# Forgetting sums by one product and six shuffles, the compressed branch's turn by two transposes, and three moves in the order of the work

**Profiler page.** The page is one execution under the profiler, slowest core; times in us unless marked ns, Lnnn a source line. Parts: engine busy times, 40 slices in busy tenths (PEclk is TensorE's granted clock), DMA queues, the critical chain, the costliest instruction groups (busy, mean ns, idle before and its releaser), DMA issues. The chain is left out here.

```text
span 2404.4 us, 39244 instructions
## 1 busy us (share of the span) xinstructions
PE 2377.6 (99%) x16611; PEld 2169.8 (90%) x16611; DVE 1640.5 (68%) x2188; ACT 1203.3 (50%) x1446; POOL 205.7 (9%) x325
## 2 busy tenths in 40 slices
PE   8999999999999999999999999999999999999998
PEld 6999998898899999899889899889988989988997
DVE  4786888787687697778678664575555556558554
ACT  4445565434434556444443456944444445694443
POOL 2000001000200000200010001210000000121000
PEclk9999999999999999999999999999999999999999
DMA  8895556797887555689588665456656556545653
GB/s 286 291 312 170 172 164 227 265 302 233 286 306 234 167 183 167 235 285 308 182 305 306 208 172 151 141 177 210 205 181 205 191 173 174 156 139 186 211 186 111
DMA packets 371582, 514.59 MB, mean 214 GB/s; under 512 B 23728, under 2 KB 312758, under 8 KB 371408
## 3 DMA queue, kind: packets, MB, share of 16 engines
q1 hardware_dynamic: 344976, 415.80, 53.9%
q0 software_dynamic: 26432, 96.30, 11.8%
HBM read 510.90 MB, written 1.13 MB: 213 GB/s over the span
## 5 line engine op out<-in xcount | busy, mean ns | idle before, releaser
L1139 DVE TENSOR_TENSOR lo<-raw,hi 128x2048 fp32r<-128x2048 f32 x354 | 810.4, 2290 | 446.5 <-ACT hi L744 445.8
L744 ACT ACTIVATE hi<-raw 128x2048 fp32r<-128x2048 f32 (+1 forms) x389 | 742.1, 1913 | 471.3 <-PE ps L1809 190.5
L1809 PE MATMUL ps<-NH,hi 128*128 128x256 f32 x3360 | 951.3, 283 | 2.0 <-DVE arena L1270 2.0
L1809 PE MATMUL ps<-NL,hi 128*128 128x256 f32 x3360 | 942.1, 280 | 0.0
L1809 PE MATMUL ps<-NH,lo 128*128 128x256 f32 x3360 | 940.6, 280 | 0.0
L1809 PEld LDWEIGHTS ps<-NH,hi 128*128 128x128 f32 x3360 | 632.4, 188 | 16.2 <-issue 10.1
L1809 PEld LDWEIGHTS ps<-NL,hi 128*128 128x128 f32 x3360 | 633.2, 188 | 3.0
L1809 PEld LDWEIGHTS ps<-NH,lo 128*128 128x128 f32 x3360 | 634.0, 189 | 0.0
L1809 PE MATMUL ps<-hi,BH 128*128 128x512 f32 x704 | 279.9, 398 | 0.0
L1809 PE MATMUL ps<-hi,NH 128*128 128x512 f32 (+4 forms) x768 | 277.2, 363 | 0.8 <-DVE lo L1139 0.6
L1809 PE MATMUL ps<-hi,BL 128*128 128x512 f32 x704 | 277.2, 394 | 0.0
(11 more groups left out here) (318 smaller groups left out, 2038.0 us busy)
## 6 DMA issues: line engine op xcount, KB each, us to landing
raw<-in_ffn_w_in SPq DMA_DIRECT2D x176, 512.0 KB, 4.9
raw<-in_ffn_w_gu SPq DMA_DIRECT2D x174, 512.0 KB, 5.9
arena<-in_ada_w POOLq DMA_DIRECT2D x72, 1024.0 KB, 6.4
raw<-in_w_in SPq DMA_DIRECT2D x92, 512.0 KB, 4.5
raw<-in_ffn_w_down SPq DMA_DIRECT2D x88, 512.0 KB, 4.4
raw<-in_ffn_w_out SPq DMA_DIRECT2D x88, 512.0 KB, 4.4
raw<-in_mix_w_in SPq DMA_DIRECT2D x86, 512.0 KB, 4.6
raw<-in_w_branch SPq DMA_DIRECT2D x16, 512.0 KB, 4.3
```

Of the source, the lines that this page charges most:

```text
L744: last = nc.scalar.activation(dst, src, ACT.Copy)
L1139: last = nc.vector.tensor_tensor(dst, src, part.bitcast(F32), ALU.subtract)
L1809: last = nc.tensor.matmul(dst, a, b, start=start and k == 0, stop=stop and k == 2, skip_group_check=skip)
```

**Old kernel.**

| | us |
|---|---|
| time, median of three runs (lowest to highest) | 2403.75 (2402.16 to 2404.01) |
| the profiled execution, its own time | 2406.49 |
| its span in the profile | 2404.4 |
| TensorE busy (share of the span) | 2377.6 (99%) |
| TensorE's weight loads, which overlap its products | 2169.8 (90%) |
| VectorE busy | 1640.5 (68%) |
| ScalarE busy | 1203.3 (50%) |
| GpSimd busy | 205.7 (9%) |
| granted clock of TensorE, mean | 1.00 |

**Task.**

```python
# x: 256 x 1024; three branches, merged by sigmoid gates
log_f = log_sigmoid(f_logit + f_bias)            # 256 tokens x 6 heads
cum = cumsum(log_f, axis=tokens)                 # the forgetting sums
s = q k^T / 8 + cum[query] - cum[key]            # forgetting attention, causal softmax, 6 heads
# nsa: kc = silu(blocks(k) @ cmp_w1[0]) @ cmp_w2[0]; vc likewise: 15 compressed tokens
p_cmp = masked_softmax(q kc^T / 8);  o_cmp = p_cmp @ vc        # 4 heads of 64
# dilated: 6 heads in 3 groups of two, with dilations 1, 4, 16; groups joined by their log-sums
merged = g_a * (y_nsa @ br_nsa) + g_b * (y_dil @ br_dil) + g_c * (y_fox @ br_fox)
h = h + ga2 * (merged @ w_out)
```

**Patch.**

- The logarithms of a head's gates are put 16 times side by side into one operand (`LFR`, eight columns to a copy, two of them zero), in place of six operands of one head each. One product pair instead of six gives the sums of head h in rows h, 8 + h and so on of bank 3; six shuffles of VectorE spread row h over all rows, in place of ScalarE's four copies out of PSUM.
- The compressed probabilities are laid out in 32 columns a group, so that two transposes of 128 columns replace eight products with the identity, and one copy replaces two. The hidden rows of the value's second product are repeated eight times for it.
- The logarithm of the gates is spread over units 4, 5 and 6 (before: 4, its copies in 5). The dilated group's "tr" and "pv", and "ctr", come one unit later.
- At a stage's entrance (all twelve stages but the first) the mean square stands between the two halves of the split of unit 3.

```diff
-SIDE2 = {4: ["lf"], 5: ["rope4", "lfb"], 6: ["rope5"], 7: ["rope6"],
-         8: ["rope7", "qk d0"], 9: ["dup", "rope8", "qk d1"], 10: ["qk d2", "ke"], 12: ["fox"], 13: ["tr d0", "hid"],
-         14: ["pv d0", "tr d1", "hidt"], 15: ["w2", "pv d1", "tr d2", "cqk"], 16: ["pv d2", "ctr", "qk s0"], 17: ["qk w0"],
+SIDE2 = {4: ["lf0"], 5: ["rope4", "lf1"], 6: ["rope5", "lfb"], 7: ["rope6"],
+         8: ["rope7", "qk d0"], 9: ["dup", "rope8", "qk d1"], 10: ["qk d2", "ke"], 12: ["fox"], 13: ["hid"],
+         14: ["tr d0", "hidt"], 15: ["w2", "pv d0", "tr d1", "cqk"], 16: ["pv d1", "tr d2", "qk s0"], 17: ["pv d2", "ctr", "qk w0"],
...
-        PTC = T8[:, 0:4, :]
+        PTC = T8[:, 0, :]
-        LFB = G2[:, 0:6, :].rearrange("p h (t k) -> p h t k", t=2)
+        LFR = G2[:, 0, :].rearrange("p (t r h) -> p t r h", t=2, h=8)
-        PC = place("block2", 8, 16)
+        PCB = place("block2", 8, 32)
+        PC = PCB[:, :, 0:16]
+        HIDV = place("block2", 8, 16)
...
# ScalarE
-                elif work == "lf":
+                elif work == "lf0":
                     act.wait_ge(dve_done, at("dve", "fx"))
...
+                elif work == "lf1":
                     act.wait_ge(dve_done, at("dve", "fexp1"))
...
-                    nc.scalar.activation(CT, ps[:, 7, 0:16].rearrange("p (a b) -> p a b", a=2), ACT.Copy)
-                    for k, b in enumerate((3, 4)):
-                        nc.scalar.activation(CS[:, 2 * k:2 * k + 2, :], ps[:, b, :].rearrange("p (a t) -> p a t", a=2), ACT.Copy)
-                    for k in range(2):
-                        ins = nc.scalar.activation(CS[:, 4 + k, :], ps[:, 5 + k, 0:T], ACT.Copy)
-                    ins.then_inc(act_done, done("act", "cs"))
+                    nc.scalar.activation(CT, ps[:, 7, 0:16].rearrange("p (a b) -> p a b", a=2), ACT.Copy).then_inc(act_done, done("act", "ct"))
...
-                    nc.scalar.activation(HID.rearrange("p a b -> p (a b)"), ps[:, 3, 448:480], ACT.Silu).then_inc(act_done, done("act", "hidt"))
+                    nc.scalar.activation(HID[:, 0, :], ps[:, 3, 448:464], ACT.Silu)
+                    nc.scalar.activation(HIDV, spread(ps[:, 3, 464:480], 1, 8), ACT.Silu).then_inc(act_done, done("act", "hidt"))
...
-                    for e in range(2):
-                        ins = nc.scalar.activation(PTC[0:16, 2 * e:2 * e + 2, :], ps[0:16, 5 + e, :].rearrange("p (a t) -> p a t", a=2), ACT.Copy)
-                    ins.then_inc(act_done, done("act", "ptc"))
+                    nc.scalar.activation(PTC, ps[:, 5, 0:T], ACT.Copy).then_inc(act_done, done("act", "ptc"))
...
# VectorE
-                for k in range(2):
-                    split_lo_half(s, 3, k)
+                split_lo_half(s, 3, 0)
                 mean_square_new(p, 1)
+                split_lo_half(s, 3, 1)
...
-                elif work == "lfb":
                     for h in range(6):
-                        last = nc.vector.tensor_copy(LFB[:, h], spread(LF[:, :, h], 2, P))
-                    last.then_inc(dve_done, done("dve", "lfb"))
+                        last = nc.vector.stream_shuffle(CS[:, h, :], ps[:, 3, 0:T], [h] * 32)
+                    last.then_inc(dve_done, done("dve", "cs"))
...
+                    nc.vector.tensor_copy(LFR, spread(LF, 2, 16)).then_inc(dve_done, done("dve", "lfb"))
...
-                    for e in range(2):
-                        last = nc.vector.tensor_tensor(window(PC[:, 4 * e, :], [[32, 2], [16, 2], [1, 16]]), window(PC[:, 4 * e, :], [[32, 2], [16, 2], [1, 16]]),
-                                                       window(CMB[:, 0, :], [[0, 2], [16, 2], [1, 16]]), ALU.mult)
-                    last.then_inc(dve_done, done("dve", "ckeep"))
+                    tiles = window(PC[:, 0, :], [[128, 2], [32, 4], [1, 16]])
+                    nc.vector.tensor_tensor(tiles, tiles, window(CMB[:, 0, :], [[16, 2], [0, 4], [1, 16]]), ALU.mult).then_inc(dve_done, done("dve", "ckeep"))
...
# TensorE
-                    for h in range(6):
-                        b, o = ((3, 0), (3, T), (4, 0), (4, T), (5, 0), (6, 0))[h]
-                        nc.tensor.matmul(ps[:, b, o:o + T], LFB[:, h, 0, :], tri, start=True, stop=False)
-                        last = nc.tensor.matmul(ps[:, b, o + P:o + T], LFB[:, h, 1, :], up, start=False, stop=True)
-                    last.then_inc(pe_done, done("pe", "fox"))
+                    first, second = (LFR[:, t].rearrange("p r h -> p (r h)") for t in range(2))
+                    nc.tensor.matmul(ps[:, 3, 0:T], first, tri, start=True, stop=False)
+                    nc.tensor.matmul(ps[:, 3, P:T], second, up, start=False, stop=True).then_inc(pe_done, done("pe", "fox"))
                 elif work == "hidt":
                     pe.wait_ge(act_done, at("act", "hid"))
+                    pe.wait_ge(dve_done, at("dve", "cs"))
...
-                    nc.tensor.matmul(ps[0:16, 4, 384:448], HID[:, 1, :], W2[:, P:192], start=True, stop=True).then_inc(pe_done, done("pe", "w2"))
+                    nc.tensor.matmul(ps[:, 4, 384:448], HIDV.rearrange("p r n -> p (r n)"), W2[:, P:192], start=True, stop=True).then_inc(pe_done, done("pe", "w2"))
...
-                    for e in range(2):
-                        for j in range(2):
-                            for t in range(2):
-                                o = T * j + P * t
-                                last = nc.tensor.matmul(ps[0:16, 5 + e, o:o + P], PC[:, 4 * e + 2 * j + t, :], ident, start=True, stop=True)
+                    for t in range(2):
+                        last = nc.tensor.transpose(ps[:, 5, P * t:P * t + P], PCB[:, 4 * t:4 * t + 4, :].rearrange("p g n -> p (g n)"), ident)
...
-                        nc.tensor.matmul(ps[64 * e:64 * e + 64, 7, 0:T], VC2[0:16, :], PTC[0:16, 2 * e + j, :], start=True, stop=False,
-                                         skip_group_check=True)
+                        rows = slice(64 * e + 32 * j, 64 * e + 32 * j + 16)
+                        nc.tensor.matmul(ps[64 * e:64 * e + 64, 7, 0:T], VC2[rows, :], PTC[rows, :], start=True, stop=False,
+                                         tile_position=(64 * e + 32 * j, 64 * e), skip_group_check=True)
...
-                    free = {"d0": (act_done, at("act", "cs")), "s0": (act_done, at("act", "ptc"))}.get(g)
+                    free = {"d0": (act_done, at("act", "ksd")), "s0": (act_done, at("act", "ptc"))}.get(g)
```

More of the change, by code:

```diff
@@ L660, in mix @@
                     nc.gpsimd.memset(KEB, 0.0).then_inc(pool_done, done("pool", "keb pads"))
+                    nc.gpsimd.memset(LF[:, :, 6:8], 0.0).then_inc(pool_done, done("pool", "lf pads"))
+                    nc.gpsimd.memset(PCB, 0.0).then_inc(pool_done, done("pool", "pc pads"))
                 for u in range(OUT1):
@@ L1042, in side2 @@
                     nc.scalar.activation(KC2, ps[:, 3, 384:400], ACT.Copy)
-                    nc.scalar.activation(VC2[0:16], ps[0:16, 4, 384:448], ACT.Copy).then_inc(act_done, done("act", "w2"))
+                    nc.scalar.activation(VC2, ps[:, 4, 384:448], ACT.Copy).then_inc(act_done, done("act", "w2"))
                 elif work == "cqk":
@@ L1592, in side2 @@
                     nc.vector.tensor_scalar(FL[:, :, 0:6], LF[:, :, 0:6], 0.0, -8.0, ALU.min, ALU.mult).then_inc(dve_done, done("dve", "fmin"))
-                    mine("fmin")
+                elif work == "lfb":
                     dve.wait_ge(act_done, at("act", "fln"))
@@ L1596, in side2 @@
                         .then_inc(dve_done, done("dve", "lf"))
-                elif work == "lfb":
+                    mine("lf")
+                    dve.wait_ge(pool_done, at("pool", "lf pads"))
+                    nc.vector.tensor_copy(LFR, spread(LF, 2, 16)).then_inc(dve_done, done("dve", "lfb"))
+                elif work == "fox":
+                    dve.wait_ge(pe_done, at("pe", "fox"))
                     for h in range(6):
-                        last = nc.vector.tensor_copy(LFB[:, h], spread(LF[:, :, h], 2, P))
-                    last.then_inc(dve_done, done("dve", "lfb"))
+                        last = nc.vector.stream_shuffle(CS[:, h, :], ps[:, 3, 0:T], [h] * 32)
+                    last.then_inc(dve_done, done("dve", "cs"))
                 elif work == "cqk":
                     dve.wait_ge(pe_done, at("pe", "cqk"))
+                    dve.wait_ge(pool_done, at("pool", "pc pads"))
                     for e in range(2):
-                        last = nc.vector.tensor_tensor(window(PC[:, 4 * e, :], [[32, 2], [16, 2], [1, 16]]), window(ps[:, 3 + e, 384:448], [[32, 2], [16, 2], [1, 16]]),
+                        last = nc.vector.tensor_tensor(window(PC[:, 2 * e, :], [[32, 2], [128, 2], [1, 16]]), window(ps[:, 3 + e, 384:448], [[32, 2], [16, 2], [1, 16]]),
                                                        window(CMK[:, 0, :], [[0, 2], [16, 2], [1, 16]]), ALU.add)
@@ L1624, in side2 @@
```

(7 more changed lines are left out.)

**Effect.** The edit hardly moved the run time (-0.2%).

| | before | after |
|---|---|---|
| time, median of 11 runs (lowest to highest), us | 2404.01 (2402.16 to 2406.85) | 2399.43 (2395.60 to 2404.77) |
| ratio, 95% interval | | 0.998 (0.9973 to 0.9988) |
| the profiled execution, its own time, us | 2406.49 | 2399.43 |
| its span, us | 2404.4 | 2397.6 |
| TensorE busy, us | 2377.6 | 2370.8 |

The kernel is faster by 4.6 us (0.2%), a third of the 13 us forecast. The eleven runs after lie further apart than before, and with them the mean granted clock: 0.999 in the fastest, 0.995 in the slowest.

A forecast was written before the change was run, and what follows sets the result against it. TensorE, busy 99% of the span, was taken to bound the kernel; 11.4 us from two mixing layers and 2.2 us from entrances gave about 13.6 us, or 2390. With a small allowance it predicted 2391 us, between 2387 and 2396.

The forecast's parts named there:

- Forgetting sums: Second half's mixing stages: six pairs of products at 0.68 us each become one, 3.4 us less TensorE time a layer.
- The six shuffles: Moved to VectorE, priced by no row; at 2.3 us each they would hold the compression's turn about 9 us a layer, 2408 us.
- The dilated turn one unit later: After the compression product: its 0.95 us idle goes, as neither the copies nor GpSimd's scaling holds it one unit later.
- The compressed turn by two transposes: In the mixing layers: 1.85 us becomes 0.3 us, so 1.5 us goes; the wider second product gives back some 0.1 us.
- The entrances: Some four second-half stage entrances: GpSimd's step hides behind the second half split, norm about 0.55 us sooner, 2.2 us in all.
- I allow a little for waits that open elsewhere.: Whole kernel: an unspecified small allowance for new waits, taking the sum's 2390 us to the predicted 2391 us.
- The sum for the mixing layers: Sums, dilated turn and compressed turn, less the wider product: 5.7 us a layer, 11.4 us for two.

**Why the forecast of 2391 us missed the 2399.4 us measured.**

The main cause: in each of the two mixing layers of the second block TensorE, which comes to the compression's scores 5.7 us earlier than before (counted from the end of unit 11, a unit being 1 MB of weights), now waits 1.76 us there for ScalarE's two copies of the compression's second product, and in the profiled execution its granted clock falls to half for 3.4 us behind that wait. With the two copies moved ahead of unit 15's gates on ScalarE, and nothing else changed, the kernel took 2391.69 us, 7.7 us less.

- *Forgetting sums, one pair of products in place of six, 3.4 us less a layer.* Right: the stretch went from 4.10 to 0.83 us, 3.3 less. The six shuffles, which the forecast could only bound, cost VectorE 2.1 us a layer, in time that it had.
- *The dilated turn one unit later waits neither for the copies nor for GpSimd, 0.95 us.* Right: the next unit's products follow the compression's product without a gap, and the turn has no wait in the trace. But the move also put 1.6 us of the dilated group's work from before the compression's scores to behind them, so TensorE comes to the scores that much sooner, which the forecast did not follow up.
- *The compressed turn by two transposes, 1.5 us less.* Right: 1.85 to 0.37 us.
- *The entrances, 2.2 us from a norm 0.55 us sooner.* Wrong in size, some 0.7 us in place of 2.2, and here its mechanism failed too: GpSimd's step was to hide behind the second half split, but it took 1.46 us beside it in place of 0.55, ending only after the split. TensorE's waits at the entrances were 3.3 us in sum before and 3.2 after, and 2.6 against 3.3 with and without the new order when the scores' wait was out of the way, 0.2 us at each of three entrances; the times, 2391.69 and 2393.29 us, do not settle more than that.
- *"I allow a little for waits that open elsewhere."* This is the step that failed: about one microsecond was allowed and some 7 were lost. The forecast asked of each moved piece of work whether its own inputs would be there, and of VectorE whether it had the time, and never followed ScalarE's queue from the weights to the scores. In ScalarE's timeline the high parts (the rounded weights) of units 16, 17 and 18, the gates of units 14 and 15 and three table loads of 1.28 us stand ahead of the two copies. With TensorE's sums short, the weights of units 16 and 17 became what ScalarE waits for (3.21 and 0.93 us): they are asked for 0.1 and 1.1 us after the end of unit 11, as before, while TensorE's way from that end to the scores shrank from 23.9 to 18.2 us. From 1468.49 ScalarE was busy without a gap until the copies ended at 1478.92. TensorE could have begun the scores at 1477.2 and began at 1478.97.
- *The clock.* The forecast took full clock throughout, as the profile before has it. After the wait and some 1.5 us of scores of 16 columns, two stretches of 2 us show 0.57 and 0.58, which is 3.4 us at half, and as much in the second layer; the next unit's products took 7.13 us in place of 5.69, and 7.39 in place of 5.88. The profiled execution's mean is 0.998, the timed runs' 0.999 to 0.995; the four runs at 0.999 took 2395.60 to 2396.90 us, so the fall is not in every execution alike. When TensorE was kept busy through the wait with 15 unused products, the clock stayed full and the time fell by 5.0 us to 2394.42; without the wait it fell by another 2.7. The Trainium skill, in "TensorE: Matmul & The Clock Gate", section "Terms", puts the penalty of a throttled stretch at its length times one minus the granted share; for 3.4 us at one half that is an estimate of 1.7 us. The trace comes near it, with 1.4 and 1.5 us more for the next unit in the two layers.

The sum for the mixing layers was right where the wait is gone. The interval from the second turn at a mixing stage's entrance to the first turn at its exit, from TensorE's timelines, for the first layer before, after, and with the copies first:

```profile
1394.49 1.12 PE L1836 MATMUL ps<-arena 128*128 128x128 f32 x8
1604.94 1.04 PE L1836 MATMUL ps<-arena 128*128 128x128 f32 x8
```

```profile
1392.08 1.06 PE L1839 MATMUL ps<-arena 128*128 128x128 f32 x8
1599.46 1.04 PE L1839 MATMUL ps<-arena 128*128 128x128 f32 x8
```

```profile
1392.06 1.06 PE L1845 MATMUL ps<-arena 128*128 128x128 f32 x8
1596.13 1.04 PE L1845 MATMUL ps<-arena 128*128 128x128 f32 x8
```

That is 210.45, 207.38 and 204.07 us; for the second layer 209.81, 208.41 and 204.80. Over both, 4.5 us less after and 11.4 us less with the copies first, and 11.4 is what the forecast had for them. That it fits so closely is in part luck: the layers gave 6.4 and 5.0 us, not 5.7 each. A wait of 0.37 us elsewhere in the first layer (up to 1425.86 before) is gone with the copies first, and one of 0.42 us in the second (up to 2025.29) is new; the forecast had neither. In all the kernel with the copies first is 12.1 us faster than the kernel before (2391.69 and 2403.76), where the forecast's sum had 13.6: what is short is the entrances. With six pairs of products at the sums again, 6.6 us of TensorE's time, and all else as changed, the kernel took 2398.75 us, no more than the changed one: the saving on the sums was lost whole at the wait.

What stays open: the profile shows why ScalarE was late, but no run changed the weights' landing or the table loads alone, so how much of the wait each of them is worth was not measured. The 7.7 us are shown as a sum, wait and low clock together; by the kernel with the wait filled the clock's part is 5.0, by the changed kernel's four runs at 0.999 it is at least 3.3. Why the clock fell less in some executions was not tried, nor why the slowest, at 0.995 and 2404.77 us, lost more of it than two such stretches hold.

**What to carry to other kernels.**

Work taken off the bound engine moves its arrival at every later meeting with another engine. Follow the other engines' queues in order, from the arrival of their data to the thing waited for, over the next few units, and compare with the new arrival time, not the old slack. Where an engine's queue carries both a short urgent copy and long work with slack, put the copy first; here that order alone was worth 7.7 us, more than the change had brought. A short wait on TensorE can cost more than its length, here 1.76 us and up to 1.5 us of low clock behind it: look at the granted clock of the stretch that follows.

**What the runs showed of the hardware.**

In both layers of the profiled execution the clock fell after a wait of 1.76 us followed by some 1.5 us of small products, with TensorE busy without a gap on either side. Before the change a wait of 0.95 us at the dilated turn had left it at 1.00, and so had one of 1.25 us at 651.73.

A GpSimd operation on one column takes 0.55 us alone and 1.46 us when it starts beside a VectorE subtraction of two SBUF operands (with the copies first, at the entrance of a feed-forward stage: 1605.84 to 1607.30, the subtraction's end being 1606.89). The Trainium skill, in "SBUF — State Buffer", section "SBUF: two separate sides", says that VectorE's operations with two SBUF inputs and GpSimd's share one port pair, and that one of the two waits until the other's instruction is over; the trace agrees, with GpSimd's end 0.4 us behind VectorE's.

A shuffle of 128 x 256 out of PSUM takes 0.46 us on VectorE and starts every 0.36 us.
